# Four store buffers per tile value in the projection, and sixteen instead of ten experts' weights cast to bfloat16 ahead of the expert stage

### What is the reference?

```python
def reference(x, norm1_w, w_in, ..., expert_w_gate, expert_w_up, expert_w_down, final_norm_w):
    h = x                                        # (2, 8192, 1024), one layer
    u = _rmsnorm(h, norm1_w[l])
    proj = u @ w_in[l]                           # 1024 -> 3104
    gq, gk, gv, gg, glf, glb, aq, ak, av = jnp.split(proj, split_at, axis=-1)
    gla_out = _gla_mixer(gq, gk, gv, gg, glf, glb, ...)    # 4 heads, both directions, chunks
    att_out = _dilated_mixer(aq, ak, av)                   # 8 heads of 64, dilations 1, 4, 16
    h = h + jnp.concatenate([gla_out, att_out], axis=-1) @ w_out[l]
    u = _rmsnorm(h, norm2_w[l])
    moe = _hier_moe(u, ...)    # top 1 of 4 groups, top 2 of its 8 experts, SwiGLU 1024 -> 512 -> 1024
    h = h + moe
    return _rmsnorm(h, final_norm_w)
```

### What was edited?

Sixteen experts are cast ahead instead of ten, among them 0 to 3; the casts are 32 in stage A (two at some tiles), 7 in G and 9 in B, instead of 21, 5 and 4. In stage C expert 0 is loaded before the first tile, expert 1 at tile 3 and expert 2 at tile 8, where before experts 0 and 1 were loaded ahead of the first tile and expert 2 at tile 9. The tile values that stage A stores (v, gate, q, k, attention v) have four buffers instead of two, with one semaphore for all stores of a buffer's tile; the added ones of v, gate, q and k lie on the columns of SbT, which stage A does not use. The input tiles x have four buffers instead of three.

```diff
@@ -32,6 +32,8 @@
 XW = 1032
 NBUF = 4
 NYB = 3
+NS = 4
+NX = 4
 
 def is_own(i):
     return T0 <= i < T0 + NTO
@@ -100,10 +102,10 @@
     XB = dscr("XB", [NROW, XW // 2], I32)
     YT = dscr("YT", [2 * OWN, D], F32)
 
-    PRE = (3, 6, 9, 12, 15, 18, 21, 24, 27, 30)
-    CAST_A = (5, 7, 8, 9, 10, 11, 12, 13, 14, 15, 16, 17, 18, 19, 20, 21, 22, 23, 25, 27, 29)
-    CAST_G = (1, 4, 7, 10, 13)
-    CAST_B = (5, 15, 25, 35)
+    PRE = (0, 1, 2, 3, 5, 7, 10, 12, 14, 17, 19, 21, 24, 26, 28, 31)
+    CAST_A = (4, 5, 6, 7, 8, 9, 9, 10, 11, 12, 12, 13, 14, 14, 15, 16, 17, 17, 18, 19, 19, 20, 21, 22, 22, 23, 24, 25, 27, 28, 30, 31)
+    CAST_G = (1, 3, 5, 7, 9, 11, 13)
+    CAST_B = (2, 7, 12, 17, 22, 27, 32, 37, 42)
     CAST_C = ()
     WGS = dscr("WGS", [len(PRE), 128, 4096], BF16)
     WUS = dscr("WUS", [len(PRE), 128, 4096], BF16)
@@ -187,13 +189,17 @@
         mk = [sb("mk%d" % i, [128, 512]) for i in range(2)]
         qrb = [sb("qrb%d" % i, [128, 512], BF16) for i in range(2)]
         krb = [sb("krb%d" % i, [128, 512], BF16) for i in range(2)]
-        vab = [sb("vab%d" % i, [128, 9, 64], BF16) for i in range(2)]
+        vab = [sb("vab%d" % i, [128, 9, 64], BF16) for i in range(NS)]
         rawq, rawk = [sb(n, [128, 8, 16]) for n in ("rawq", "rawk")]
         abq, abk = [sb(n, [128, 256]).rearrange("p (a h x y) -> p a h x y", a=2, h=8, x=2) for n in ("abq", "abk")]
         sqq, sqk = [v.rearrange("p (h d) -> p h d", h=8) for v in mk]
         nrm = sb("nrm", [128, 16])
 
-        AR.off = M1
+        AR.off = M1 - 2048
+        for name, bufs in (("vbf", vbf), ("gbf", gbf), ("qrb", qrb), ("krb", krb)):
+            for i in range(2, NS):
+                bufs.append(sb("%s%d" % (name, i), [128, 512], BF16))
+        assert AR.off == M1
         vb4 = [sb("vb4%d" % i, [128, 512], BF16) for i in range(4)]
         gb4 = [sb("gb4%d" % i, [128, 512], BF16) for i in range(4)]
         sgg = [sb("sgg%d" % i, [128, 512]) for i in range(3)]
@@ -396,9 +402,10 @@
         d_v, a_g, a_aq, a_ak, a_av, d_vone = sem("d_v"), sem("a_g"), sem("a_aq"), sem("a_ak"), sem("a_av"), sem("d_vone")
         d_msk, pl_att, d_kv, a_SfT = sem("d_msk"), sem("pl_att"), sem("d_kv"), sem("a_SfT")
         pl_rt, d_rope, pl_sq, d_nrm, d_nmax = sem("pl_rt"), sem("d_rope"), sem("pl_sq"), sem("d_nrm"), sem("d_nmax")
-        st_gvg, st_qs, st_kvs = sem2("st_gvg"), sem2("st_qs"), sem2("st_kvs")
+        st_tile = [sem("st_tile%d" % i) for i in range(NS)]
         a_bw, d_bw = sem("a_bw"), sem("d_bw")
 
+        stored = lambda j: sum(80 if is_own(x) else 32 for x in range(j % NS, j + 1, NS))
         nown = lambda j: max(0, min(j - T0, NTO))
...
@@ -524,7 +531,7 @@
                         for hh in range(2):
                             h = 2 * (blk % 2) + hh
                             ins = e.matmul(t[hh * 64:(hh + 1) * 64, blk * 128:(blk + 1) * 128], lhsT=ke[:, blk, hh * 64:(hh + 1) * 64],
-                                           rhs=vbf[j % 2][:, h * 128:(h + 1) * 128], start=True, stop=True)
+                                           rhs=vbf[j % NS][:, h * 128:(h + 1) * 128], start=True, stop=True)
                     ins.then_inc(p_u, 1)
 
...
@@ -601,10 +608,10 @@
                             e.wait_ge(pl_ki, io)
                         e.activation(out=E2, in_=Pc, func=AF.Exp, scale=1.0 / 16.0)
                         e.activation(out=E1, in_=Pc, func=AF.Exp, scale=-1.0 / 16.0).then_inc(a_E12, 1)
-                        if io > 1:
-                            e.wait_ge(st_gvg[b], 32 * (io // 2))
+                        if io >= NS:
+                            e.wait_ge(st_tile[n % NS], stored(n - NS))
                         e.wait_ge(p_u, U["g", n] + 1)
-                        e.activation(out=gbf[b], in_=bank("g", n)[:, :], func=AF.Copy).then_inc(a_g, 1)
+                        e.activation(out=gbf[n % NS], in_=bank("g", n)[:, :], func=AF.Copy).then_inc(a_g, 1)
                 if j >= 0:
                     b0, b1 = blocks(j)
                     e.wait_ge(p_ke, j + 1)
...
@@ -688,21 +695,20 @@
                     b = n % 2
                     b0, b1 = blocks(n)
                     e.wait_ge(p_u, U["v", n] + 1)
-                    if n > 1:
-                        e.wait_ge(p_u, U["kv", n - 2] + 1)
-                        if nown(n - 1) > nown(n - 2):
-                            e.wait_ge(st_gvg[b], 32 * (nown(n - 2) // 2 + 1))
-                    e.tensor_copy(out=vbf[b], in_=bank("v", n)[:, :]).then_inc(d_v, 1)
-                    if n > 1:
-                        e.wait_ge(st_kvs[b], 32 * (n // 2))
-                        e.wait_ge(d_vone, n - 1)
-                    e.tensor_copy(out=vab[b][:, 8, :], in_=vc[:, n:n + 1].broadcast_to([128, 64])).then_inc(d_vone, 1)
+                    if n >= NS:
+                        e.wait_ge(p_u, U["kv", n - NS] + 1)
+                        e.wait_ge(st_tile[n % NS], stored(n - NS))
+                    e.tensor_copy(out=vbf[n % NS], in_=bank("v", n)[:, :]).then_inc(d_v, 1)
+                    if n >= NS:
+                        e.wait_ge(st_tile[n % NS], stored(n - NS))
+                        e.wait_ge(d_vone, n - NS + 1)
+                    e.tensor_copy(out=vab[n % NS][:, 8, :], in_=vc[:, n:n + 1].broadcast_to([128, 64])).then_inc(d_vone, 1)
                 if j >= 0:
...
@@ -770,8 +776,9 @@
             e.wait_ge(c_sp, C_SP)
             for n in range(NTW + 1):
                 j = n - 1
-                if n in CAST_A:
-                    cast(e, CAST_A.index(n), c_pre)
+                for m in range(NCA):
+                    if CAST_A[m] == n:
+                        cast(e, m, c_pre)
...
@@ -820,37 +827,37 @@
                                         in1=E2.rearrange("p (a c) t -> p a (c t)", a=2), op=ALU.mult).then_inc(pl_ki, 1)
 
         def sp_x(e, i):
-            if i > 2:
-                e.wait_ge(d_xn, i - 2)
-            e.dma_start(out=xt[i % 3], in_=xw[i * 128:(i + 1) * 128, :]).then_inc(ld_x[i % 3], 16)
+            if i >= NX:
+                e.wait_ge(d_xn, i - NX + 1)
+            e.dma_start(out=xt[i % NX], in_=xw[i * 128:(i + 1) * 128, :]).then_inc(ld_x[i % NX], 16)
 
         def sp_A(e):
             for n in range(NTW + 1):
                 j = n - 1
-                b1, b2 = n % 2, j % 2
+                b2 = j % NS
                 if n == 5:
                     sp_const_late(e)
-                if n + 3 < NTW:
-                    sp_x(e, n + 3)
+                if n == 0:
+                    sp_x(e, 3)
+                if n + NX < NTW:
+                    sp_x(e, n + NX)
                 if j >= 0:
                     if is_own(j):
                         jo = nown(j)
                         e.wait_ge(d_v, j + 1)
-                        e.dma_start(out=GV[jo * 128:(jo + 1) * 128, :], in_=vbf[b2]).then_inc(st_gvg[b2], 16)
+                        e.dma_start(out=GV[jo * 128:(jo + 1) * 128, :], in_=vbf[b2]).then_inc(st_tile[b2], 16)
                         e.wait_ge(a_g, jo + 1)
...
                         e.wait_ge(d_rope, R0[j] + 1)
-                        e.dma_start(out=QS[jo * 128:(jo + 1) * 128, :], in_=qrb[b2]).then_inc(st_qs[b2], 16)
+                        e.dma_start(out=QS[jo * 128:(jo + 1) * 128, :], in_=qrb[b2]).then_inc(st_tile[b2], 16)
                     e.wait_ge(d_rope, R0[j + 1])
-                    e.dma_start(out=KS[j * 128:(j + 1) * 128, :], in_=krb[b2]).then_inc(st_kvs[b2], 16)
-            for b in range(2):
-                e.wait_ge(st_gvg[b], 32 * (NTO // 2))
-                e.wait_ge(st_qs[b], 16 * (NTO // 2))
-                e.wait_ge(st_kvs[b], 32 * (NTW // 2))
+                    e.dma_start(out=KS[j * 128:(j + 1) * 128, :], in_=krb[b2]).then_inc(st_tile[b2], 16)
+            for b in range(NS):
+                e.wait_ge(st_tile[b], stored(NTW - NS + b))
@@ -1565,14 +1572,12 @@
         def pool_C(e, bound):
 
             e.wait_ge(c_pre, 16 * NCB)
-            for ex in range(2):
-                load_expert(e, ex)
+            load_expert(e, 0)
 
             for io in range(NTO):
-                if io == 9:
-
-                    e.wait_ge(p_cg, 2 * 8)
-                    load_expert(e, 2)
+                if io in (3, 8):
+                    e.wait_ge(p_cg, 2 * (io - 1))
+                    load_expert(e, 1 + io // 8)
                 e.wait_ge(d_u2, io + 1)
                 e.tensor_copy(out=u2tok[:, io, 0:D].rearrange("t (c p) -> t c p", c=8),
                               in_=u2[io % 2].rearrange("t (p c) -> t c p", c=8)).then_inc(pl_u2, 1)
```

More of the change, by code:

```diff
@@ L162, in build_program @@
         wtile = {c0: sb("win%d" % c0, [128, 8, c1 - c0], BF16) for c0, c1 in WIN_COLS}
-        xt = [sb("xt%d" % i, [128, D]) for i in range(3)]
+        xt = [sb("xt%d" % i, [128, D]) for i in range(NX)]
         junk = sb("junk", [128, D], BF16)
@@ L385, in dve_const @@
             e.memset(lrT[1][32:33, :], 1.0).then_inc(c_dve, 1)
-        ld_x = [sem("ld_x%d" % i) for i in range(3)]
```

(51 more changed lines are left out.)

### What does the profiler show before the change?

One profiled execution on the slowest core, in us unless ns is written; L12 is line 12 of the kernel. 1 busy time (PEld: TensorE's weight loads), 2 busy tenths in 40 slices (PEclk: granted clock), 3 DMA queues, 4 the chain that ended last, 5 costly groups with the idle time before them and its releaser, 6 DMA issues.

```text
span 1665.6 us, 32191 instructions; the slowest of 8 cores (1617.8 to 1665.6 us)
## 1 busy us (share of the span) xinstructions
PE 1196.5 (72%) x9987; PEld 764.8 (46%) x10108; DVE 811.8 (49%) x1770; ACT 649.3 (39%) x1539; POOL 634.3 (38%) x713
## 2 busy tenths in 40 slices
PE   2999999999846656735885058877887878888500
PEld 1555555555424434523554045555565555565300
DVE  1445555555444538992335424434443444444367
ACT  2556566565556798772332011111111111111133
POOL 1225455553333334322224545444454544454100
PEclk8888888888955599977887579999898998999855
DMA  9686656565378839938773329999999999999898
GB/s 190 139 162 143 145 131 147 131 142 116 80 146 206 250 90 214 306 69 164 216 202 127 154 80 166 230 228 200 206 218 237 178 229 218 213 197 225 285 280 326
DMA packets 115137, 307.36 MB, mean 185 GB/s; under 512 B 35765, under 2 KB 69813, under 8 KB 96604
## 3 DMA queue, kind: packets, MB, share of 16 engines
q0 software_dynamic: 47424, 166.28, 50.3%
q1 hardware_dynamic: 67548, 139.02, 26.7%
HBM read 533.48 MB, written 133.39 MB: 400 GB/s over the span
## 4 chain that ended last, share of the span: by engine, by line
PE 46%; DMA 27%; issue 9%; ACT 5%; DVE 5%; POOL 5%; POOLq 1%; SPq 1%; ACTq 0%; DVEq 0%
PE p_pf L458 14%; DMA arena<-XB,arena 13%; PE p_pf L1751 5%; PE p_pf L1802 4%; DMA H<-arena 3%; PE p_pf L478 3%; DMA out<-arena 3%; PE p_pf L1763 2%; ACT arena L1218 2%; DMA arena<-KS 2%; DMA arena<-w_in 2%; PE p_pf L499 2%; PE p_pb L1194 2%; PE p_pf L1775 2%; PE p_pb L1346 1%
## 5 line engine op out<-in xcount | busy, mean ns | idle before, releaser
L458 PE MATMUL p_pf<-arena 128*128 128x512 bf16 x976 | 272.3, 435 | 12.7 <-DMA arena<-w_in 7.0
L1751 PEld LDWEIGHTS p_pf<-arena 128*128 128x128 bf16 x2048 | 175.5, 100 | 11.4 <-issue 5.8
L1751 PE MATMUL p_pf<-arena 128*128 128x192 bf16 x2048 | 180.0, 250 | 0.0
L458 PEld LDWEIGHTS p_pf<-arena 128*128 128x128 bf16 x1024 | 106.8, 108 | 141.3 <-issue 130.3
L1839 ACT ACTIVATE arena<-p_pf 128x192 f32<-128x192 f32 x128 | 42.1, 330 | 307.9 <-PE p_pf L1751 295.3
L1218 ACT ACTIVATE arena<-p_pf,arena 128x512 bf16<-128x512 f32 x192 | 128.4, 823 | 21.9 <-PE p_pf L1167 21.7
L1654 POOL DMA_INDIRECT arena<-ewg,arena x30 | 31.0, 1034 | 247.6 <-PE p_pf L1802 236.7
L1763 PE MATMUL p_pf<-arena 128*128 128x512 bf16 x450 | 102.0, 379 | 1.6
L1194 PE MATMUL p_pb<-arena 128*64 128x128 bf16 (+1 forms) x1280 | 65.6, 241 | 47.6 <-POOL arena L1240 22.3
L1240 POOL TENSOR_TENSOR arena<-arena 128x512 bf16<-128x512 bf16 x48 | 56.6, 1179 | 96.6 <-ACT arena L1218 96.6
L1919 DVE TENSOR_TENSOR arena<-arena,p_pf 128x192 bf16<-128x192 f32 x128 | 45.2, 354 | 87.7 <-ACT arena L1839 77.5
(11 more groups left out here) (263 smaller groups left out, 2678.0 us busy)
## 6 DMA issues: line engine op xcount, KB each, us to landing
arena<-xw SPq DMA_DIRECT2D x48, 512.0 KB, 4.4
arena<-ewg POOLq DMA_DIRECT2D x22, 1024.0 KB, 12.2
arena<-ewu POOLq DMA_DIRECT2D x22, 1024.0 KB, 19.5
arena<-ewd POOLq DMA_DIRECT2D x22, 1024.0 KB, 23.2
XB<-arena SPq DMA_DIRECT2D x19, 1032.0 KB, 20.0
arena<-YT SPq DMA_DIRECT2D x16, 1024.0 KB, 11.3
WGS<-ewg POOLq DMA_DIRECT2D x10, 1024.0 KB, 11.7
WUS<-ewu POOLq DMA_DIRECT2D x10, 1024.0 KB, 11.6
```

What stands on the lines that cost most here:

```text
L458: ins = e.matmul(t[:, 0:c1 - c0], lhsT=xnT[i % 2][:, c, :], rhs=wtile[c0][:, c, :], start=(c == 0), stop=(c == 7))
L1751: ins = e.matmul(pf[u % 3][:, t * 256:t * 256 + CAP], lhsT=w[:, c, fc * 128:(fc + 1) * 128], rhs=xT[ex % 2][:, c, :], start=(c == 0), stop ...
```

### What were the times without the change?

| | |
|---|---|
| time, median of 3 runs | 1651.42 us (1649.85 to 1732.75) |
| the profiled execution's own time | 1667.29 us |
| its span, slowest core (0) | 1665.6 us |
| spans of the 8 cores | 1617.8 to 1665.6 us |
| mean granted TensorE clock, die 0 / die 1 | 0.824 / 0.862 |
| PE busy / DVE / ACT / POOL | 72% / 49% / 39% / 38% of the span |
| DMA queues q0 (GpSimd's) / q1 (SyncE's) | 50.3% / 26.7% of 16 engines' span |

### What happened to the run time?

Run time went up by 2.4%.

The kernel after takes 1692 us where the one before takes 1652 us: the ratio is 1.0236, with a 95% interval of 1.0191 to 1.0281. It is slower; whether by more than 2% the interval leaves open.

The account below looks back on a forecast made before the run. The prediction took DMA to bound the expert stage, TensorE the input projection, and VectorE's store waits to cost time in the output projection: 1651 - 19 - 27 + 7 = 1612 us, range 1592 to 1638.

Parts of the forecast that it names:

- eleven more casts in the projection: Input projection, paced by TensorE: 11 added casts, 58 us of DMA, raise the DMA share from 0.57 to about 0.7; nothing lost.
- 5.3 us of DMA time per cast: DMA price estimated from the kernel's opening: 1 MB of bf16 cast from float32 costs about 5.3 us.
- The four store buffers: Input projection: the four store buffers take up later stores, so no time was expected to be lost there.
- The attention stages: Late casts delay loads: 5 us lost in the gated linear attention stage and 2 us in attention.
- the output projection: Three raw experts become cast ones and the second loads at tile 3: 27 of VectorE's 41.5 us wait come back.
- the expert stage: Raw experts loaded there fall from 19 to 16, removing 23 us of DMA, of which 19 us were counted.
- the forecast's 7.7 us of DMA: Expert stage: DMA time saved for each expert loaded already cast, 8.3 us, instead of raw, 16 us.
- The other side: Late casts delay loads by half of 95 us, output projection returns only 10: about 1684 us; slower by over 2%: 0.08.

### Why was the prediction wrong?

The prediction was 1612 us, 40 us faster; the kernel came out 40 us slower. The main cause: the 11 casts added to the input projection do not fit beside its other traffic once both cores of a pair run it. That stage grew from 418.6 to 484.0 us on the median core, by 65 us where nothing was forecast.

- **The failed step: eleven more casts in the projection, counted as 58 us of DMA and then as nothing.** The prediction took 5.3 us of DMA time per cast and held it fixed, added 58 us to a share of 0.57, came to about 0.7, and took the rest for free time. Three readings failed. The 5.3 us came from the first 60 us, called nearly all casting loads; but 4.70 of some 11.4 MB there were not on the casting queue, and that queue alone gives 6.4 us. The share of 0.57 was read on a core with a granted clock of 0.83; from 140 to 420 us it was 0.59 on this core and 0.62 to 0.67 on the six that ran at 0.99 or more. And the price did not stay: it was 5.7 to 6.6 us over the cores before and is 9.0 to 9.5 us after. By the prices of core 3, thirty-two casts at 9.5 us are 304 us, against 21 at 6.6 us, 139 us: 165 us more of DMA time and not 58, and the share came out at 0.98 from 140 to 420 us.
- **A high price alone costs nothing.** With 21 casts in the projection and four buffers one core paid 9.2 us per cast at a share of 0.83, and its projection took 415.3 us. With 32 casts and two buffers a cast took 7.7 to 8.4 us at a share of 0.84 to 0.89, and the projection took 489 us. What divides the fast from the slow is the traffic, by this estimate: a cast from DRAM to DRAM reads two bytes for each byte it writes, so it counts three bytes per byte written, and the other queue one. Before, the eight cores moved 255 to 271 GB/s each from 140 to 420 us (core 3: (3 x 17.83 + 22.28) MB in 280 us), and with 21 casts and four buffers 253 to 269. In the kernel after they moved 317 to 328 (core 3: (3 x 24.12 + 17.54) MB, 321 GB/s), and with two buffers 301 to 328.
- **Why there is no more: the neighbour.** The same program on one core alone pays 5.6 us per cast, moves (3 x 25.17 + 22.28) MB, 349 GB/s, at share 0.73, and runs the projection in 410.7 us. On cores 0 and 1 it pays 9.3 us, moves 320 and 323 GB/s, and takes 487.2 and 474.5 us, as with all eight. So the limit is one that cores 0 and 1 share; that it is the memory and not a path to it, no run separates. The shortfall fell on the other queue: it moved 22.28 MB beside 24 casts on the lone core and 17.54 MB beside 23 on core 3 of the eight, and this queue brings the x tiles. The Trainium skill, page HBM Reference, section Specifications (TRN2), has two cores share about 716 GB/s of their memory, some 358 each when both stream and about 425 for one alone; by that rule the traces agree in kind, with some 320 GB/s per core measured here in a mix of reads and writes.
- **How full engines stop TensorE.** Loads of x landed after 24.0 us instead of 5.2, SyncE was held up to 28.89 us in issuing one DMA, with the x loads behind it, and ScalarE waited 58.7 us for x. TensorE's wait on ScalarE in that stage went from 19.1 to 75.2 us on core 3, whose projection grew by 67 us. The page DMA: Bandwidth & Descriptors of the Trainium skill, section Issuing engines are not separate DMA queues, says that the DMAs of all issuing engines run on the same 16 engines and interleave; by that rule the trace agrees, since stores and x loads on one queue slowed with the casts on the other.
- **The clock is not the cause.** In the projection six cores had a granted clock of 0.97 or 0.98 before, and all had 0.90 to 0.92 after. With all 32 casts and two buffers, two cores at 0.80 and 0.81 took 499.9 and 483.2 us, and the six at 0.90 or 0.91 took 483.1 to 505.2.
- **The four store buffers.** "The four store buffers take up later stores" failed: a store was still waited for, 31.1 us in two waits, and with two buffers and the same casts the stage took 489 instead of 484 us. Buffers bridge a late store; they do not help where the traffic of the whole stage is more than the pair of cores gets.
- **The attention stages.** Forecast were 5 and 2 us lost; measured 18 and 13. In the gated linear attention TensorE waited for loads of k and q before, 31.2 us on core 3, and waits 55.1 us now, 24 us more where this core's stage grew by 23. With the projection's casts put back to 21 and these stages left with 7 and 8 casts, they stayed at 124.1 and 197.7 us, so the projection does not hand this loss down. On one core alone, with all added casts, they took 97.0 and 178.9 us, so here too the neighbour's traffic is needed. In the dilated attention the chain ran through SyncE's issue of V loads, one of them 17.37 us long; that its 13 us come from its own five added casts alone, with those of the stage before it put back, was not tried.
- **Right: the output projection.** Forecast 27 us, measured 29, with the wait for H2 stores down from 41.5 to 8.5 us. With only ten experts cast but the first four among them the stage took 187.6 us, as with sixteen, so this gain never needed the added volume.
- **Right: the expert stage.** Forecast 19 us, measured 19 together with the final norm. With six cast experts among those loaded there instead of twelve, it took 714.0 against 676.3 us, 38 us for six experts, 6.3 us each: of the forecast's 7.7 us of DMA the most part counts.
- **The other side was named, not believed.** The forecast's strongest way to a slower kernel put half of the added 95 us of casts onto the path, at the projection's last tiles and in the attention stages, and came to about 1684 us; slower by over 2% had a chance of 0.08. That 1684 lies near 1692 is partly luck: it gave the output projection back 10 us where 29 came, and two thirds of the measured loss of 96 us (65 + 18 + 13) lie in the projection, where nothing was forecast.

With the cast count put back to thirty and the first four experts kept among them the kernel took 1633.6 and 1636.5 us, beside 1643.5 and 1660.1 us before it on the same chip: the 30 us of the output projection were kept, and the expert stage took 714.0 us, 19 more than before.

### What carries over to other kernels?

A transfer moved into a stage whose DMA share is 0.6 is not free because 0.4 is left. Ask what both cores of a pair move together in GB/s, count a DRAM-to-DRAM cast as three bytes per byte written, and hold the sum against a stretch where the same mix is known to be full. Read the share on a core at full clock. When prefetched work is spread over several stages, add it where the trace shows neither DMA waits nor high traffic, and see whether the gain needs the volume at all: here a different choice of which ten experts to cast gave all of one stage's gain, 30 us, for 19 us lost in another.

### What did the runs show of the hardware?

- The DMA share is time in packets, not work done. From 140 to 420 us a cast took 5.6 us on a lone core. With 21 casts in the stage and all cores at work it took, on cores at full clock, 6.2 to 6.6 us with two buffers and 7.7 to 9.4 us with four, the stage being as short each time. With 32 casts it took 7.7 to 8.4 us with two buffers and 9.0 to 9.5 us with four. Whether the buffers make that difference or the chips, which were not the same, stays open. A share read at light load understates what more traffic will take, and a share alone does not tell whether a stage is full.
- The cores of other pairs did not matter: two cores gave 487.2 and 474.5 us for the projection, eight gave 473.1 to 491.1.
- Issuing a DMA is not always short. With the engines full SyncE's store issue at one line ranged from 319 ns to 22.64 us, and all behind it on SyncE waited.

```profile
L853 SPq DMA_DIRECT2D VS<-arena x32: 319/320/22640, 43.0 to 483.0; - x32
```

This row of the kernel after gives the shortest, median and longest issue in ns, and the first and last start in us.
